# Start-up order of a hybrid decoder step: where the first weight tile, the constants and two query/key tiles are placed

**Profiler page.** How to read it: one execution, slowest core, us unless ns; L and a number is a source line. 1 busy time by engine, 2 the same in 40 slices (tenths; PEclk the granted TensorE clock), 3 DMA queues, 4 the chain that set the end, 5 groups by cost and what they waited for, 6 DMA issues and landing times.

```text
span 2487.0 us, 41490 instructions
## 1 busy us (share of the span) xinstructions
PE 2358.7 (95%) x15788; PEld 2282.0 (92%) x15788; DVE 1543.8 (62%) x2412; ACT 716.7 (29%) x954; POOL 1145.1 (46%) x712
## 2 busy tenths in 40 slices
PE   6999989887998999999989999999989999999997
PEld 5999989786997999999989999999979999999996
DVE  7323713775867259999347666674207777777775
ACT  3212410564111001111134444444103333333332
POOL 3444331333553446666634444434563555555520
PEclk9999996898998999999989999999989999999998
DMA  4344445335654446664334444444368999999972
GB/s 159 103 147 154 126 147 165 120 121 173 191 182 123 135 155 202 206 212 150 124 136 171 160 156 172 162 171 165 132 204 279 338 334 320 342 315 344 328 250 72
DMA packets 318698, 475.24 MB, mean 191 GB/s; under 512 B 18448, under 2 KB 229008, under 8 KB 314784
## 3 DMA queue, kind: packets, MB, share of 16 engines
q1 hardware_dynamic: 185536, 256.47, 31.6%
q10 hardware_dynamic: 110560, 150.56, 17.6%
q0 software_dynamic: 22528, 67.19, 7.6%
HBM read 392.75 MB, written 148.52 MB: 218 GB/s over the span
## 4 chain that ended last, share of the span: by engine, by line
PE 85%; DVE 8%; ACT 3%; ACTq 1%; issue 1%; DMA 1%; POOL 1%; SPq 0%; DVEq 0%; POOLq 0%
PE ps L461 51%; PE ps L718 24%; PE ps L691 4%; PE ps L600 1%; PE ps L649 1%; PE ps L545 1%; PE ps L592 1%; DVE rstd L1336 1%; DVE rr L1326 1%; ACTq L1023 0%; DVE rstd L1325 0%; DVE h_lo L1102 0%; PE ps L506 0%; ACT L838 0%; ACT L918 0%
## 5 line engine op out<-in xcount | busy, mean ns | idle before, releaser
L408 POOL TENSOR_SCALAR w_hi<-w_raw 128x1024 fp32r<-128x1024 f32 x226 | 262.1, 1160 | 981.7 <-issue 737.3
L411 POOL TENSOR_TENSOR w_lo<-w_raw,w_hi 128x1024 fp32r<-128x1024 f32 x226 | 577.8, 2556 | 18.9
L461 PE MATMUL ps<-n_hi,w_hi 128*128 128x288 f32 x2048 | 444.0, 298 | 4.4 <-POOL w_lo L411 3.7
L461 PE MATMUL ps<-n_lo,w_hi 128*128 128x288 f32 x2048 | 438.9, 295 | 0.0
L461 PE MATMUL ps<-n_hi,w_lo 128*128 128x288 f32 x2048 | 437.4, 295 | 0.0
L718 PE MATMUL ps<-c_hi,w_hi 128*128 128x448 f32 x1024 | 370.2, 362 | 10.9 <-DVE w_lo L1603 10.1
L718 PE MATMUL ps<-c_hi,w_lo 128*128 128x448 f32 x1024 | 372.8, 364 | 0.0
L718 PE MATMUL ps<-c_lo,w_hi 128*128 128x448 f32 x1024 | 372.2, 363 | 0.0
L461 PEld LDWEIGHTS ps<-n_hi,w_hi 128*128 128x128 f32 x2048 | 326.5, 189 | 6.0 <-POOL w_lo L411 4.9
L461 PEld LDWEIGHTS ps<-n_hi,w_lo 128*128 128x128 f32 x2048 | 329.9, 188 | 0.0
L461 PEld LDWEIGHTS ps<-n_lo,w_hi 128*128 128x128 f32 x2048 | 328.7, 188 | 0.0
(11 more groups left out here) (248 smaller groups left out, 3542.8 us busy)
## 6 DMA issues: line engine op xcount, KB each, us to landing
v_rows<-in_down SPq DMA_DIRECT2D x128, 512.0 KB, 5.2
w_raw<-in_up SPq DMA_DIRECT2D x128, 512.0 KB, 3.3
w_raw<-in_down SPq DMA_DIRECT2D x128, 512.0 KB, 6.4
w_raw<-in_trunk SPq DMA_DIRECT2D x96, 512.0 KB, 3.3
act_scratch<-ast ACTq DMA_DIRECT2D x128, 288.0 KB, 2.1
c_act<-act_scratch ACTq DMA_DIRECT2D x16, 1792.0 KB, 11.6
gate_scratch<-gst ACTq DMA_DIRECT2D x28, 1024.0 KB, 4.2
c_gate<-gate_scratch ACTq DMA_DIRECT2D x15, 1792.0 KB, 25.8
```

Of the source, the lines that this page charges most:

```text
L408: nc.gpsimd.tensor_scalar(w_hi[j % 2][:, :, :], w_raw[j][:, :, :], 1.0, 1.0, ALU.mult, ALU.mult).then_inc(w_hi_done, 1)
L411: nc.gpsimd.tensor_tensor(w_lo[j % 2][:, :, :], w_raw[j][:, :, :], f(w_hi[j % 2][:, :, :]), ALU.subtract).then_inc(w_split, 1)
L461: last = nc.tensor.matmul(ps[:, 2 * p + a, 0:w], wt[:, k, :], act[:, k, t0 + a * w:t0 + (a + 1) * w], start=k == 0 and part == 0, stop=k = ...
```

**Old kernel.**

- median of 3 runs: 2491.53 us
- profiled execution, its own time: 2488.83 us
- its span in the profile: 2487.0 us
- TensorE busy: 2358.7 us, 95%
- VectorE busy: 1543.8 us, 62%
- GpSimd busy: 1145.1 us, 46%
- mean granted TensorE clock: 0.968
- share of TensorE in the chain that ended last: 85%

**Computes.**

```python
hn = rmsnorm(x, norm1_g)
xa, ga, q, k, v, r, gl, za, zb = split_in(hn @ w_in)     # q, k: 512 columns each, gl: 16
log_alpha = jax.nn.log_sigmoid((gl @ gla_wg + gla_bg).astype(F32)) / GLA_TAU
o, S_new = gla_scan(qh, kh, vh, gh, S0, front)
```

**Patch.** The first weight tile is queued on the SyncE queue behind the first of the four loads of x; before, it came behind all four. ScalarE issues the seven constant loads other than `col` behind its eight squares of the first norm and ahead of the root; before, it issued them first of all. TensorE runs query/key tile 4 ahead of the gate projection and tile 5 between it and the four head products; before, both came behind the head products.

```diff
-            for i in range(4):
+            def x_load(i):
                 sp.dma_start(x[:, 2 * i:2 * i + 2, :], xT[:, 2 * i:2 * i + 2, :]).then_inc(x_in[i], 16)
...
-            for j in range(KT):
+            x_load(0)
+            load(trunk, None, 0, 0)
+            for i in range(1, 4):
+                x_load(i)
+            for j in range(1, KT):
                 load(trunk, None, 0, j)
...
             queries_keys(0)
             norm(0)
-            for n in range(1, 4):
+            for n in range(1, 5):
                 queries_keys(n)
...
             last.then_inc(gl_done, 1)
+            queries_keys(5)
             pe.wait_ge(gl_copied, 1)
...
-            for n in range(4, 8):
+            for n in range(6, 8):
                 queries_keys(n)
...
-            for n, (dst, src) in enumerate(loads):
-                act.dma_start(dst, src).then_inc(const_in if n else col_in, 16)
+            act.dma_start(*loads[0]).then_inc(col_in, 16)
...
                     A(sq[:, t0:], x[:, k, t0:], ACT.Square).then_inc(sq_done, 1)
+                if r == 0:
+                    for dst, src in loads[1:]:
+                        act.dma_start(dst, src).then_inc(const_in, 16)
                 act.wait_ge(ms_done, r + 1)
                 A(halves(rstd[:, t0:]), opair(2) if r else pair(2), ACT.Sqrt, bias=epsc, scale=1.0 / D
```

**After the run.** About level: a run takes 0.31% less time than it did.

The change took the time from 2489.79 us to 2480.49 us (medians of 9 runs each; the three runs of the kernel before that were known ahead are among its nine). The ratio is 0.9969 with a 95% interval of 0.9958 to 0.9979, so 0.21% to 0.42% were gained, 5 to 10 us. It agrees with the means, 2488.9 and 2481.1 us, which are 7.8 us apart. The medians are 9.3 us apart because the runs of the kernel before fall into two groups, 2485.1 to 2486.8 us and 2489.8 to 2492.1 us, and its median is the lowest of the upper group. Spans of the profiled executions: 2487.0 us before, 2479.6 us after.

A forecast was written before the change was run, and what follows sets the result against it. TensorE was taken to bound nearly the whole span, its idle or slow stretches in the first 100 us counting. Terms 0.5 - 2.4 + 4.4 + 2.2 + 0.8 = 5.5 us gained; forecast 2486.3 us, 2482.5 to 2490.5 in 8 of 10 cases.

The forecast's parts named there:

- the price of the late constant loads: ScalarE's seven issues, 4.2 us, moved behind the squares: root 3.3 us late, tile 2 waiting about 2.4 us.
- Early first tile: Tile 0: first weights land some 5 us earlier, but VectorE's and ScalarE's blocks of x end it; 0 to 1 us gained.
- Late root: ScalarE in the first norm: issues behind the squares push the root from 28.87 to about 32.2 us, 3.3 us late.
- the wait of tile 2: TensorE at tile 2, needing the bank freed by VectorE's copy of tile 0: waits about 2.4 us, before nothing.
- The feared case: Late root stalls tiles 2 to 4 by 3.3 us each, clock falls, constants late: gain eaten, time about 2493 us.
- The idle time ahead of the projection: TensorE's 5.42 us idle ahead of the gate projection: tile 4 fills all but about 1 us, 4.4 us gained.
- The clock through the projection: Gate projection, 10.3 us at mean clock 0.79: with TensorE busy before it, about 2.2 us come back.
- VectorE's copy behind the projection: Behind the gate projection: tile 5 covers the projection's copy, about 0.8 us gained.
- the working of GpSimd's splits on VectorE: First norm: the two splits slow VectorE's blocks by sharing their time wherever they lie.

**Why the prediction was wrong.**

The main cause of the measured gain is the one query/key tile put ahead of the gate projection. TensorE had stood idle for 5.4 us there, waiting for VectorE's normalised blocks, and its granted clock fell to 0.5 (1.2 GHz) in that time and stayed there for the first 4.3 of the projection's 10.3 us. With this one tile moved and nothing else, the value tiles began 6.6 us earlier and the kernel took 0.9974 of its time (0.9965 to 0.9984). With both tiles moved and the loads left as they were it took 0.9963 (0.9948 to 0.9977), and the whole change 0.9969 (0.9958 to 0.9979).

The prediction was 2486.3 us, a gain of 5.2 us on the 2491.5 us of the time, with a range from 2482.5 us; measured were 2480.5 us. The direction was right and the gain too small. Part of the distance is not the change. The three runs of the kernel before that the prediction started from (2489.8 to 2491.7 us) all lie in the upper group of its runs; over nine runs its mean is 2488.9 us, 2.6 us under their median. By the means the change gained 7.8 us, so the gain itself was forecast 2.6 us too small, and the last 0.6 us are the median of the new kernel against its mean.

The step that failed is the price of the late constant loads: they were to hold the root back by 3.3 us, and a later tile, which waits for the root's chain, by 2.4 us. The root came 0.5 us late, and the cost up to the end of the fourth tile was 1.0 us.

Point by point, with what the two traces show:

- Early first tile, expected 0.5 us within 0 to 1: TensorE's reduction of the squares for the norm came 1.2 us earlier (26.43 against 27.64 us), a little above that. The reasoning, that VectorE's blocks and not the weights end tile 0, was right. The first weights were there 6.8 us earlier and TensorE then waited for VectorE block by block.
- Late root (ScalarE's root, from which VectorE makes the norm factor) and the wait of tile 2, expected at -2.4 us: this is the term that failed. The root came 0.5 us late, not 3.3 us, and tile 2 waited 0.7 us. The feared case, that this delay stalls tiles 2 to 4 in turn, did not come: tile 3 waited for nothing and tile 4 for 0.6 us. The prediction lined the seven issues up behind the last square and took the 4.2 us that they had cost at the start. They ran beside that square, from its start at 24.80 us, and took 3.2 us; the issue of the mask load took 0.45 us instead of 1.07 us. That the squares themselves ended 1.2 us earlier was left out of this term too. From the reduction's start to the end of tile 3 TensorE needed 20.9 us before and 21.8 us after, so the term is -1.0 us (20.86 against 21.83 unrounded).
- The idle time ahead of the projection, expected 4.4 us: 5.4 us became 0.6 us, 4.8 us gained.
- The clock through the projection, expected 2.2 us: 10.26 us became 8.15 us, 2.1 us gained. Matmuls that compute nothing, put into the idle time of the old kernel, did the same to the projection (8.15 us), so idleness ahead of it was the cause. By itself the faster projection brought no measurable time (ratio 1.0006, 0.9997 to 1.0016): the clock's next stay at the lower level, around the four head products behind the projection, began earlier and lasted 3.4 us longer.
- VectorE's copy behind the projection, now covered by the second moved tile, expected 0.8 us: 0.85 us of idle time gone.

1.2 - 1.0 + 4.8 + 2.1 + 0.85 = 7.95 us; the first value tile came 7.7 us earlier. The rest, 0.3 us, is about what the two moved tiles lost by standing singly: from their first matmul to the work behind them TensorE needed 6.73 and 6.75 us, and 6.56 us for a tile within a row of tiles.

Net, the prediction charged the loads with 0.5 - 2.4 = -1.9 us. Alone they measured 0: ratio 0.9996 (0.9987 to 1.0006), with the projection starting at 53.94 us against 53.91 us. Their two effects cancel, because VectorE's chain to the last normalised block absorbs both. The root is 0.8 us late, but the copy of tile 1 no longer waits 0.4 us for TensorE, and GpSimd's split of tile 3 stretches VectorE's operations by 0.5 us less. Taking the loads at 0, the prediction's own other terms sum to 4.4 + 2.2 + 0.8 = 7.4 us.

The prediction also had the working of GpSimd's splits on VectorE wrong. In the trace after the change GpSimd's low part of the first tile runs from 7.62 to 9.97 us, and VectorE's subtraction of two SBUF operands, which takes 0.76 us elsewhere, starts at 7.83 us and ends at 10.60 us: it ended 0.63 us behind GpSimd, less than its own 0.76 us, so it got hardly anything done beside it. The Trainium skill, "SBUF — State Buffer", section "SBUF: two separate sides", says that where a VectorE operation has two SBUF inputs and GpSimd's reads SBUF, the port pair that they share is an exclusive lock for the whole instruction, and the trace agrees. The prediction wrote of shared time and took the loss as the same wherever it lies. What counts is which operation of VectorE is caught: the high part of the first tile (6.50 to 7.54 us) now fell where VectorE stood idle. Before the change the splits stretched four of VectorE's operations in the first norm, by 5.87 us in all; now it was three, by 4.93 us. Of the 1.2 us by which the reduction came earlier, 0.9 us are this, and by the other 0.3 us VectorE's first subtraction started earlier.

Not settled is how long the clock stays at its lower level around the head products. It was 6.8 us before the change and with it, 3.4 us with the two tiles alone and 10.2 us with the filling matmuls, though the head products are the same in all of them. Half of such a stay is lost time, so two kernels that differ by 1 or 2 us here can't be ranked by one execution. Nor is it settled what sets the time at the lower clock further on, by which single executions differ by some 3 us more, or why the runs of the kernel before fall into two groups.

**What to carry to other kernels.**

- When the engine that bounds the kernel waits for another, look for work of its own that is ready and can be moved in. Here the move paid twice, by the gap of 4.8 us and by 2.1 us of clock behind it, but only at that gap: the same tile one place further on brought 0.5 us instead of 6.6 us. Filling the gap with empty matmuls brought the clock back and no time.
- An earlier load brings nothing while the chain on another engine ends last: here the first matmul came 7.3 us earlier and no time was gained.
- The price of a group of issues is not a constant to be moved along with them. See what runs beside them at the new place, and follow both ends of a chain that is shifted before charging it to the bound engine.

**What the runs showed of the hardware.**

- ScalarE's queue issued loads while a square ran: the issue at 24.80 us beside the square of 24.79 to 25.49 us. The table load came behind the issues, at 28.07 us.
- The issue of the 512 KB mask load took 1.07 us at the start, beside the loads of x, and 0.45 us at 25.66 us.
- An idle stretch of 5.4 us let the granted clock fall: it was 1.00 up to 51 us, 0.63 from 51.0 to 52.5 us and 0.50 from there, in the table by stretch of the kernel before:

```profile
48.50:51.00 2.50, 0.00 (x0) 0.00 (x0) 2.50 (x4) 0.83 (x2) 2.24 (x2) 1.00 0.91 293
51.00:52.50 1.50, 0.00 (x0) 0.00 (x0) 1.50 (x1) 0.07 (x1) 1.50 (x1) 0.63 0.36 107
52.50:53.90 1.40, 0.00 (x0) 0.00 (x0) 1.40 (x3) 0.01 (x1) 0.04 (x1) 0.50 0.13 29
53.90:55.90 2.00, 1.99 (x5) 0.61 (x6) 1.92 (x3) 1.97 (x2) 0.00 (x0) 0.50 0.92 289
55.90:57.90 2.00, 2.00 (x6) 0.63 (x5) 0.86 (x3) 0.21 (x1) 0.00 (x0) 0.50 0.73 208
57.90:59.90 2.00, 2.00 (x9) 0.76 (x8) 0.00 (x0) 0.00 (x0) 0.00 (x0) 0.92 0.05 15
```

- The clock also falls around the head products (16 rows of weights), whose gaps are only 0.5 to 0.9 us, in every kernel of this study. What triggers it there was not tested. The Trainium skill, "TensorE: Matmul & The Clock Gate", section "A second HAM failure mode: psum-queue depth-cycling", describes falls in another kernel with short gaps between groups of matmuls; that the gaps are the cause here no run shows.
- From 18.3 to 23.9 us, in the first matmuls of the kernel before, the profile gives a granted clock of 1.00 while a pair of matmuls of 296 columns takes 0.69 us, where it takes 0.44 us from 24.3 us on. There the figure and the lengths disagree, and the lengths are to be read.
